# Delta rule of a hybrid decoder layer: jobs merged by estimated length, element-wise jobs also beside the inner products and the transitions

## The chip, the cores and the metric

One core of a Trainium2 chip runs the whole layer as one program. The metric is the device time of one execution in microseconds (us); lower is better.

## The reference, cut to what matters

The layer has two SwiGLU half-steps, an input projection, latent attention, RWKV-7 time mixing, a gated merge and an embedding term, for 1024 prompt tokens and 8 x 4 sample tokens. The change touches the RWKV-7 part alone, which the reference writes as a scan over tokens with a 64 x 64 state per head:

```
def step(S, inp):
    rt, wt, kt, vt, at, bt = inp
    sa = jnp.einsum("bhvk,bhk->bhv", S, at)
    S = S * wt[:, :, None, :] + sa[..., None] * bt[:, :, None, :] + vt[..., None] * kt[:, :, None, :]
    return S, jnp.einsum("bhvk,bhk->bhv", S, rt)
...
y, s_new = _wkv_scan(s0.astype(jnp.float32), rh, hd(decay), kh, vh, -kk, kk * ah)
mu = jnp.mean(y, axis=-1, keepdims=True)
var = jnp.mean(jnp.square(y - mu), axis=-1, keepdims=True)
y = ((y - mu) * lax.rsqrt(var + GN_EPS)).reshape(b, s, RWKV_DIM) * lw["rwkv_ln_w"] + lw["rwkv_ln_b"]
```

Before it, k, r, v, the decay, the gate and the normalised key direction are made by element-wise work and small products with weights. After it come the group norm, a bonus term and the gate.

## The kernel before, in words

The program is a row of phases, one behind the other; all that is spoken of here is `rwkv_phase` (from line 2106). It doesn't scan token by token. The 512 channels are four pairs of heads (128 partitions each), the 1056 tokens are nine tiles of 128 (the ninth holds the 32 sample tokens), and three tiles of one pair are a **group**. There are 12 groups (`NI`), two of 384 tokens and one of 288 in each pair.

What is done for a group is cut into named **jobs**, in four lists:

- `ahead_of(i)`: the element-wise preparation of group i, 17 jobs. Products with small weights run on PE and are taken from PSUM by ACT (`w`, `a`, `g`) or DVE (`norm`, `rksum`). The others are whole-group operations of 128x384: `mix_k` (three on DVE: L2515, L2518, L2538), `scan` (L2542), `mix_r`, `kp`, `kt` (L2559, and L2560 for `rk`, which the PE job `rksum` waits for), `ar_r` (L2564), `kn` (L2567, L2569), `ar_a` (L2572, and L2574 for `bt`). ACT takes the exponentials (`exp`), and POOL a share of `scan`, `mix_v`, `kt` and `ar_a`.
- `start_of(i)` and `rest_of(i)`: the products inside a chunk, for the three tiles in turn. `turn` transposes four tensors (L2706, out by ACT). `products` are the inner products (L2711, L2716; DVE masks them, L2603 and L2605). `seed` adds the identity (L2527, DVE). Four levels of `off` (PE L2725, DVE L2608, a "step") and `grow` (PE L2732 and L2735, DVE L2613) build the inverse of a triangular matrix. `nv` and `gh` follow (PE L2741 and L2748, out by ACT), then `rgy` (DVE L2619, ACT `y_in`), the transitions `trans` (PE L2765, DVE L2627) and `add` (PE L2771 and L2773).
- `chain_of(i)`: four steps a tile that hand the state on (`chain`, PE L2786, DVE L2636), and the output `y` (PE L2663, DVE L2645).
- `after_of(i)`: the group norm: `mean` (PE L2693, DVE L2592), `ysq`, `var`, `yroot`, `yscale` (L2577) and `ygate` (three operations on POOL).

`spread` is one more kind: three operations on POOL for a tile (L2402 twice, L2410), which spread rows over chunks for `trans` and `add`.

One list, `jobs`, sets the order. Every engine walks through that list and does its own part of each job, so all queues follow one order, and no engine skips a job that waits. In the turn of group i stand: the start and the rest of group i, the chain of group i - 1, the preparation of group i + 1 and the norm of group i - 2. The lists are put together by `merged(x, more)`, which spreads the second list evenly over the first, by count. PSUM has eight banks here: `y` has one of its own, and each other PE job takes the next of seven, so that a job waits until the one seven before it has been taken out of its bank.

```
out = []
for n, item in enumerate(x):
    out += [item] + more[n * len(more) // len(x):(n + 1) * len(more) // len(x)]
return out
```

Of the kernel before, what the change touches and what calls it, by code (L numbers as in the profile page):

```python
# [2105 lines left out]
def rwkv_phase(nc, env, masks, lw, lg, proj, shift, params, lora_w, not_start, state_in, yb_dram,  # L2106
# [10 lines left out]
    LEVELS, GT, BANKS, HB = 4, 3, 7, P // 2  # L2117
# [5 lines left out]
    with Phase(nc) as ctx:  # L2123
        def sb(n, shape):
            return ctx.enter_context(nc.sbuf_tensor(f"rw_{n}", shape, F32))
# [10 lines left out]
        bt, kt, bh, kh, v = (sb(n, [P, GT, GC]) for n in ("bt", "kt", "bh", "kh", "v"))  # L2136
        g_out, bonus = sb("g_out", [P, 4, GC]), sb("bonus", [P, 4, GC])
        e_c = sb("e_c", [P, GT, 16])
        y, y_sq, y_inv = sb("y", [P, 2, GC]), sb("y_sq", [P, GC]), sb("y_inv", [P, GC])
# [5 lines left out]
        gh = sb("gh", [P, GT, 2, P])  # L2145
        rg, y_in = sb("rg", [P, GT, P]), sb("y_in", [P, GT, P])
        b_exp, k_exp = sb("b_exp", [P, 16, P]), sb("k_exp", [P, 16, P])
        decay, trans, add = (sb(n, [P, 16, 64]) for n in ("decay", "trans", "add"))
# [22 lines left out]
        def halves(t):  # L2171
            return 1 if t % NTILE == NTILE - 1 else 2
# [7 lines left out]
        def tiles_of(i):  # L2180
            return range(i * GT, (i + 1) * GT)

        def start_of(i):
            g = tiles_of(i)
            first = [("turn", t, 0) for t in g]
            first += [("products", t, h) for t in g for h in range(2)]
            first += [("seed", t, 0) for t in g]
            for lv in range(LEVELS):
                first += [("off", t, lv) for t in g] + [("grow", t, lv) for t in g]
            return first + [("nv", t, 0) for t in g] + [("gh", t, 0) for t in g]  # L2190

        def rest_of(i):
            g = tiles_of(i)
            rest = [("rgy", t, a) for t in g for a in range(halves(t))]
            return rest + [("trans", t, 0) for t in g] + [("add", t, 0) for t in g]

        def chain_of(i):
            chain = []
            for t in tiles_of(i):
                n = 1 if t % NTILE == NTILE - 1 else P // CHUNK  # L2200
                chain += [("chain", t, c) for c in range(n)] + [("y", t, 0)]
            return chain
# [5 lines left out]
        def ahead_of(i):  # L2208
            return [(kind, i, 0) for kind in AHEAD] if i < NI else []

        def after_of(i):
            return [(kind, i, 0) for kind in AFTER] if 0 <= i < NI else []

        def spread_of(i):
            return [("spread", t, 0) for t in tiles_of(i)]

        def merged(x, more):

            out = []
            for n, item in enumerate(x):  # L2220
                out += [item] + more[n * len(more) // len(x):(n + 1) * len(more) // len(x)]
            return out

        jobs = ahead_of(0)
        for i in range(NI):
            beside = merged(ahead_of(i + 1), after_of(i - 2)) if i + 1 < NI else after_of(i - 2)
            now = merged(start_of(i), chain_of(i - 1)) if i else start_of(i)
            jobs += merged(now, spread_of(i) + beside) + rest_of(i)
        jobs += merged(chain_of(NI - 1), after_of(NI - 2)) + after_of(NI - 1)

        NO_PE = ("mix_k", "scan", "sq", "mix_r", "exp", "mix_v", "root", "kp", "kt", "ar_r", "kn", "ar_a", "ysq",
# [791 lines left out]
```

## Time and profile before

| | |
|---|---|
| median of 3 runs | 3797.13 us (3793.44 to 3805.7) |
| the profiled execution | 3798.92 us, of which the span of its instructions is 3797.1 |
| mean granted TensorE clock in it | 0.944 of full speed |
| PE busy | 3436.2 us (90%) |
| DVE busy | 1678.9 us (44%) |
| ACT busy | 935.5 us (25%) |
| POOL busy | 428.2 us (11%) |

A row of the timeline has the start, the duration, the engine, the line of the kernel, what is written and read, how many instructions are merged in it, and in brackets how long the engine had been idle and whom it waited for. PE is the matmul engine, DVE the vector engine, ACT the scalar engine, POOL the GpSimd engine. A granted clock of 1.0 is 2.4 GHz, one of 0.5 is 1.2 GHz. The phase spoken of takes the time from about 2070 to 2553 us of the span.

### The profile page before, as it was taken

What the parts mean: (1) busy time and instruction counts of PE and PEld (TensorE: products, weight loads), DVE (VectorE), ACT (ScalarE), POOL (GpSimd) and SP (SyncE); (2) the same over time, 40 slices, a digit from 0 to 9 for tenths busy, and PEclk for the clock granted to TensorE, in tenths of its full rate; (3) what the DMA queues carried; (4) which work ended last, traced back from release to release, by engine and by line L of the source; (5) the groups of instructions that cost most, each with busy time, mean ns of one, the idle gap of its engine ahead of it and who ended that gap; (6) DMA issues with size and microseconds to landing.
All of it is one profiled execution on the core that took longest, in us unless ns stands there. A gap on an engine that the chain in (4) does not pass through costs nothing. (4 is left out here: it accounts for less than half of the span.)

```text
span 3797.1 us, 69816 instructions
## 1 busy us (share of the span) xinstructions
PE 3436.2 (90%) x29021; PEld 3071.1 (81%) x29021; DVE 1678.9 (44%) x2939; ACT 935.5 (25%) x1619; POOL 428.2 (11%) x452
## 2 busy tenths in 40 slices
PE   7999999979999799979994888878979999999877
PEld 6999999978999646756663676768969999999866
DVE  3343343353222245435443777755243344344454
ACT  3111111121001104534442333324241111111231
POOL 0000000020000000033331444430010000000112
PEclk9999999989999898989996899989989999999988
DMA  2111111123222300056553010004131011011032
GB/s 104 35 55 45 40 50 45 40 78 115 90 90 90 123 2 13 9 190 206 195 201 86 14 32 25 16 32 175 35 130 50 35 52 49 34 52 47 24 139 99
DMA packets 118587, 279.27 MB, mean 74 GB/s; under 512 B 45876, under 2 KB 56948, under 8 KB 117780
## 3 DMA queue, kind: packets, MB, share of 16 engines
q1 hardware_dynamic: 99892, 199.87, 15.7%
q0 software_dynamic: 18432, 75.51, 5.8%
q8 instruction: 212, 3.47, 0.4%
q14 instruction: 51, 0.42, 0.0%
HBM read 231.41 MB, written 43.80 MB: 72 GB/s over the span
## 5 line engine op out<-in xcount | busy, mean ns | idle before, releaser
L79 PE MATMUL f_psg<-f_u_hi,f_w_hi 128*128 128x352 f32 x1056 | 348.7, 330 | 46.1 <-DVE f_u_lo L359 23.0
L590 DVE TENSOR_TENSOR c_x<-c_x,f_psd 128x352 f32<-128x352 f32 x480 | 246.2, 519 | 317.0 <-PE f_psd L81 317.0
L79 PE MATMUL f_psd<-f_hid_hi,f_w_hi 128*128 128x352 f32 x1056 | 349.8, 331 | 18.2 <-DVE c_x L590 9.8
L475 ACT ACTIVATE f_w_hi<-f_raw 128x1024 fp32r<-128x1024 f32 x132 | 136.8, 1054 | 912.6 <-PE f_psd L81 352.0
L80 PE MATMUL f_psg<-f_u_lo,f_w_hi 128*128 128x352 f32 x1056 | 343.5, 325 | 0.0
L81 PE MATMUL f_psg<-f_u_hi,f_w_lo 128*128 128x352 f32 x1056 | 343.4, 325 | 0.0
L79 PE MATMUL f_psu<-f_u_hi,f_w_hi 128*128 128x352 f32 x1056 | 341.6, 323 | 0.4 <-DVE f_w_lo L479 0.4
L80 PE MATMUL f_psd<-f_hid_lo,f_w_hi 128*128 128x352 f32 x1056 | 341.3, 323 | 0.0
L81 PE MATMUL f_psd<-f_hid_hi,f_w_lo 128*128 128x352 f32 x1056 | 340.9, 323 | 0.0
L80 PE MATMUL f_psu<-f_u_lo,f_w_hi 128*128 128x352 f32 x1056 | 339.1, 321 | 0.0
L81 PE MATMUL f_psu<-f_u_hi,f_w_lo 128*128 128x352 f32 x1056 | 338.7, 321 | 0.0
L479 DVE TENSOR_TENSOR f_w_lo<-f_raw,f_w_hi 128x1024 fp32r<-128x1024 f32 x132 | 161.6, 1238 | 361.2 <-ACT f_w_hi L475 361.2
L79 PE MATMUL in_ps<-in_u_hi,inw_hi 128*128 128x352 f32 x864 | 284.3, 329 | 12.3 <-DVE in_u_lo L359 8.9
L81 PE MATMUL in_ps<-in_u_hi,inw_lo 128*128 128x352 f32 x864 | 282.0, 326 | 0.0
L80 PE MATMUL in_ps<-in_u_lo,inw_hi 128*128 128x352 f32 x864 | 280.5, 325 | 0.0
L79 PEld LDWEIGHTS f_psg<-f_u_hi,f_w_hi 128*128 128x128 f32 x1056 | 202.4, 192 | 58.2 <-DVE f_u_lo L359 30.0
L118 POOL TENSOR_TENSOR n_total<-n_total,n_sq 128x1056 f32<-128x1056 f32 x18 | 44.5, 2470 | 1687.4 <-ACT n_sq L111 1687.4
L79 PEld LDWEIGHTS f_psd<-f_hid_hi,f_w_hi 128*128 128x128 f32 x1056 | 199.3, 189 | 35.0 <-DVE c_x L590 20.2
L80 PEld LDWEIGHTS f_psg<-f_u_lo,f_w_hi 128*128 128x128 f32 x1056 | 202.9, 192 | 0.0
L81 PEld LDWEIGHTS f_psg<-f_u_hi,f_w_lo 128*128 128x128 f32 x1056 | 202.2, 192 | 0.0
L80 PEld LDWEIGHTS f_psd<-f_hid_lo,f_w_hi 128*128 128x128 f32 x1056 | 199.7, 189 | 0.0
L81 PEld LDWEIGHTS f_psd<-f_hid_hi,f_w_lo 128*128 128x128 f32 x1056 | 199.6, 189 | 0.0
(403 smaller groups left out, 7178.6 us busy)
## 6 DMA issues: line engine op xcount, KB each, us to landing
f_raw<-in_ffn_gu SPq DMA_DIRECT2D x88, 512.0 KB, 4.2
f_raw<-in_ffn_d SPq DMA_DIRECT2D x44, 512.0 KB, 3.8
proj<-in_out SPq DMA_DIRECT2D x36, 528.0 KB, 2.9
inw_raw<-in_w_in_units SPq DMA_DIRECT2D x36, 512.0 KB, 3.9
h<-c_x SPq DMA_DIRECT2D x24, 528.0 KB, 2.9
c_x<-proj SPq DMA_DIRECT2D x16, 528.0 KB, 4.3
mgw_raw<-in_merge_units SPq DMA_DIRECT2D x16, 512.0 KB, 4.6
plw_raw<-in_ple_units SPq DMA_DIRECT2D x8, 640.0 KB, 3.9
```

The lines of the kernel that those rows point to most:

```text
L79: pe.matmul(out, w_hi, x_hi, start=start, stop=False)
L80: pe.matmul(out, w_hi, x_lo, start=False, stop=False)
L81: return pe.matmul(out, w_lo, x_hi, start=False, stop=stop)
L118: eng.tensor_tensor(total, total, self.buf.sq[:, c % 2, :], ALU.add).then_inc(self.added, 1)
L475: act.activation(w_hi[:, u % 3, :], raw[:, u % 3, :], ACT.Copy).then_inc(hi_done, 1)
L479: dve.tensor_tensor(w_lo[:, u % 3, :], raw[:, u % 3, :], w_hi[:, u % 3, :], ALU.subtract).then_inc(lo_done, 1)
L590: dve.tensor_tensor(a, a, ps_d[:, n % 2, 0:TB], ALU.add).then_inc(added, 1)
```

## The change

Three things change, all in the order of the list. `merged` spreads the second list over the first by **estimated length** (the table `COST`), not by count: an item of the second list follows as soon as the share of the first list's length that has passed covers it. The jobs `rgy` and `trans` (the list `rest[:sums]`) are now part of the list over which `spread`, the preparation and the norm are laid; before, they followed as a block with `add`. And the norm is spread over the preparation by length too.

```diff
+        COST = dict(turn=3, products=8, seed=5, off=4, grow=6, nv=2, gh=3, rgy=3, trans=5, add=5, chain=4, y=4, w=5, a=5,
+                    mix_k=20, scan=10, g=8, sq=1, mix_r=12, norm=6, exp=1, mix_v=6, root=1, kp=10, kt=15, rksum=6,
+                    ar_r=6, kn=11, ar_a=19, mean=6, ysq=1, var=1, yroot=1, yscale=6, ygate=1, spread=1)
+
+        def weight(x):
+            return sum(COST[job[0]] for job in x)
+
         def merged(x, more):
 
-            out = []
-            for n, item in enumerate(x):
-                out += [item] + more[n * len(more) // len(x):(n + 1) * len(more) // len(x)]
-            return out
+            out, n = [], 0
+            for m, item in enumerate(x):
+                out.append(item)
+                share = weight(x[:m + 1]) * weight(more) / weight(x)
+                while n < len(more) and weight(more[:n + 1]) <= share:
+                    out.append(more[n])
+                    n += 1
+            return out + more[n:]
 
         jobs = ahead_of(0)
         for i in range(NI):
             beside = merged(ahead_of(i + 1), after_of(i - 2)) if i + 1 < NI else after_of(i - 2)
+            rest = rest_of(i)
+            sums = len(rest) - GT
             now = merged(start_of(i), chain_of(i - 1)) if i else start_of(i)
-            jobs += merged(now, spread_of(i) + beside) + rest_of(i)
+            jobs += merged(now + rest[:sums], spread_of(i) + beside) + rest[sums:]
         jobs += merged(chain_of(NI - 1), after_of(NI - 2)) + after_of(NI - 1)
```

In the changed kernel every line below these stands 13 further down (L2527 is L2540 there).

**DVE at the seeds of the fourth group (tiles 9 to 11).** Before:

```order
L2527 TENSOR_TENSOR rw_xx<-rw_xx,c_ident_half 128x256 x2
L2515 TENSOR_TENSOR rw_k<-rw_padded 128x384
L2518 SCALAR_TENSOR_TENSOR rw_k<-rw_k,rw_par,rw_padded 128x384
L2538 TENSOR_SCALAR rw_kk<-rw_k,rw_par 128x384
L2636 TENSOR_TENSOR rw_s<-rw_ps,rw_add 128x64
L2527 TENSOR_TENSOR rw_xx<-rw_xx,c_ident_half 128x256
L2592 SCALAR_TENSOR_TENSOR rw_y<-rw_ps,rw_y 128x384
L2608 TENSOR_TENSOR rw_step<-rw_ps,c_level 128x128 x2
L2542 SCALAR_TENSOR_TENSOR rw_cum<-rw_starts,rw_sg 128x384
L2636 TENSOR_TENSOR rw_s<-rw_ps,rw_add 128x64
L2608 TENSOR_TENSOR rw_step<-rw_ps,c_level 128x128
L2613 TENSOR_TENSOR rw_xx<-rw_xx,rw_ps 128x256 x3
```

The same place now:

```order
L2528 TENSOR_TENSOR rw_k<-rw_padded 128x384
L2531 SCALAR_TENSOR_TENSOR rw_k<-rw_k,rw_par,rw_padded 128x384
L2551 TENSOR_SCALAR rw_kk<-rw_k,rw_par 128x384
L2649 TENSOR_TENSOR rw_s<-rw_ps,rw_add 128x64
L2540 TENSOR_TENSOR rw_xx<-rw_xx,c_ident_half 128x256 x2
L2555 SCALAR_TENSOR_TENSOR rw_cum<-rw_starts,rw_sg 128x384
L2540 TENSOR_TENSOR rw_xx<-rw_xx,c_ident_half 128x256
L2649 TENSOR_TENSOR rw_s<-rw_ps,rw_add 128x64
L2621 TENSOR_TENSOR rw_step<-rw_ps,c_level 128x128 x3
L2626 TENSOR_TENSOR rw_xx<-rw_xx,rw_ps 128x256
L2658 TENSOR_TENSOR rw_y<-rw_ps,rw_y_in 128x128
L2626 TENSOR_TENSOR rw_xx<-rw_xx,rw_ps 128x256
```

`mix_k` now stands ahead of all three seeds and `scan` between the second and the third; the steps and the first `grow` have no whole-group operation between them. The norm's `mean` (L2592) has left this place for the next level.

**PE at the same place**, from the last chain step among the inner products to the first `grow`. Before:

```order
L2786 MATMUL rw_ps<-rw_s,rw_trans 64x64 x2
L2663 MATMUL rw_ps<-rw_rg,rw_s 64x32 x2
L2693 MATMUL rw_ps<-rw_y,c_block_ones 128x384
L2725 MATMUL rw_ps<-rw_xx,rw_prod 64x64 x8
L2786 MATMUL rw_ps<-rw_s,rw_trans 64x64 x2
L2725 MATMUL rw_ps<-rw_xx,rw_prod 64x64 x4
L2679 MATMUL rw_ps<-c_lg,rw_lora 128x384
L2732 MATMUL rw_ps<-rw_step,rw_xx 64x64 x2
L2735 MATMUL rw_ps<-rw_xx,rw_step 64x64 x2
```

Now:

```order
L2799 MATMUL rw_ps<-rw_s,rw_trans 64x64 x2
L2676 MATMUL rw_ps<-rw_rg,rw_s 64x32 x2
L2799 MATMUL rw_ps<-rw_s,rw_trans 64x64 x2
L2738 MATMUL rw_ps<-rw_xx,rw_prod 64x64 x4
L2692 MATMUL rw_ps<-c_lg,rw_lora 128x384
L2738 MATMUL rw_ps<-rw_xx,rw_prod 64x64 x8
L2745 MATMUL rw_ps<-rw_step,rw_xx 64x64 x2
L2748 MATMUL rw_ps<-rw_xx,rw_step 64x64 x2
```

The product of `g` (L2679, now L2692) stood between the last `off` and the first `grow`, and now follows the first `off`. The product of `mean` (L2693) is gone from here.

**DVE at the end of the fourth group**, from the sample tile's chain step to the next group. Before:

```order
L2639 TENSOR_TENSOR rw_s<-rw_ps,rw_add 128x512
L2567 TENSOR_TENSOR rw_kk<-rw_kk 128x384
L2569 TENSOR_TENSOR rw_a_in<-rw_kk,rw_a_in 128x384
L2572 SCALAR_TENSOR_TENSOR rw_ar<-rw_kk,rw_sg 128x3x128
L2574 TENSOR_TENSOR rw_bt<-rw_a_in,rw_cum 128x384
L2645 TENSOR_TENSOR rw_y<-rw_ps,rw_y_in 128x32
L2619 TENSOR_TENSOR rw_rg<-rw_ps,rw_ar 128x64 x6
L2627 TENSOR_TENSOR rw_trans<-rw_ps,rw_decay 128x256 x3
L2636 TENSOR_TENSOR rw_s<-rw_ps,rw_add 128x64
L2603 TENSOR_TENSOR rw_prod<-rw_ps,c_strict 128x256
```

Now:

```order
L2652 TENSOR_TENSOR rw_s<-rw_ps,rw_add 128x512
L2580 TENSOR_TENSOR rw_kk<-rw_kk 128x384
L2582 TENSOR_TENSOR rw_a_in<-rw_kk,rw_a_in 128x384
L2658 TENSOR_TENSOR rw_y<-rw_ps,rw_y_in 128x32
L2632 TENSOR_TENSOR rw_rg<-rw_ps,rw_ar 128x64 x6
L2640 TENSOR_TENSOR rw_trans<-rw_ps,rw_decay 128x256
L2585 SCALAR_TENSOR_TENSOR rw_ar<-rw_kk,rw_sg 128x3x128
L2587 TENSOR_TENSOR rw_bt<-rw_a_in,rw_cum 128x384
L2640 TENSOR_TENSOR rw_trans<-rw_ps,rw_decay 128x256 x2
L2590 TENSOR_TENSOR rw_y<-rw_y,rw_y_inv 128x384
L2616 TENSOR_TENSOR rw_prod<-rw_ps,c_strict 128x256
```

`ar_a` (two operations) now follows the first transition, and `yscale` the last; the next group's first inner product comes ahead of the first chain step.

## Rows read from the trace of the kernel before

**Rows 1.** The page's first line

```profile
span 3797.1 us, 69816 instructions
```

**Rows 2.** Busy us (instructions) in the phase: PE, PEld, DVE, ACT, POOL; clock, DMA

```profile
2130.00:2560.00 430.00, 361.62 (x7777) 295.14 (x7769) 310.00 (x921) 147.16 (x361) 175.93 (x192) 0.91 0.09 22
```

**Rows 3.** The inner products on DVE, six a group: first and last start

```profile
L2603 DVE TENSOR_TENSOR rw_prod<-rw_ps,c_strict x72: 410/414/426, 2093.9 to 2507.6; 128x256 f32<-128x256 f32 x72
```

**Rows 4.** DVE's waits, 2126 to 2503 us: total, times, longest

```profile
DVE rw_s L2636 <- PE rw_ps L2786: 29.1, 8, 4.1
DVE rw_prod L2603 <- PE rw_ps L2716: 22.6, 19, 5.2
DVE rw_xx L2613 <- PE rw_ps L2735: 17.9, 24, 1.6
```

**Rows 5.** Waits of PE and its weight loads, same stretch

```profile
PE rw_ps L2693 <- DVE rw_rk L2560: 8.3, 10, 1.1
...
PEld rw_ps L2765 <- ACT rw_y_in L2503: 4.0, 7, 1.0
```

**Rows 6.** Timeline of DVE, start and first level of the fourth group

```profile
2203.55 0.42 DVE L2603 TENSOR_TENSOR rw_prod<-rw_ps,c_strict 128x256 f32<-128x256 f32 x1 [5.20 <-PE rw_ps L2716]
...
2207.63 1.64 DVE L2527 TENSOR_TENSOR rw_xx<-rw_xx,c_ident_half 128x256 f32<-128x256 f32 x2
2209.19 1.39 DVE L2515 TENSOR_TENSOR rw_k<-rw_padded 128x384 f32<-128x384 f32 x1
...
2211.97 0.42 DVE L2527 TENSOR_TENSOR rw_xx<-rw_xx,c_ident_half 128x256 f32<-128x256 f32 x1
2212.30 0.55 DVE L2592 SCALAR_TENSOR_TENSOR rw_y<-rw_ps,rw_y 128x384 f32<-128x384 f32 x1
2212.77 0.48 DVE L2608 TENSOR_TENSOR rw_step<-rw_ps,c_level 128x128 f32<-128x128 f32 x2
2213.17 0.94 DVE L2542 TENSOR_TENSOR_SCAN rw_cum<-rw_starts,rw_sg 128x384 f32<-128x384 f32 x1
...
2215.62 0.42 DVE L2613 TENSOR_TENSOR rw_xx<-rw_xx,rw_ps 128x256 f32<-128x256 f32 x1 [1.19 <-PE rw_ps L2735]
2216.47 0.93 DVE L2613 TENSOR_TENSOR rw_xx<-rw_xx,rw_ps 128x256 f32<-128x256 f32 x2 [0.43 <-PE rw_ps L2735]
```

**Rows 7.** Timeline of PE at the same place

```profile
2207.82 0.91 PE L2693 MATMUL rw_ps<-rw_y,c_block_ones 128*128 128x384 f32 x2
...
2212.20 0.33 PE L2786 MATMUL rw_ps<-rw_s,rw_trans 64*64 64x64 f32 x4 [2.34 <-DVE rw_s L2636]
...
2212.91 1.61 PE L2679 MATMUL rw_ps<-c_lg,rw_lora 128*128 128x384 f32 x2
```

**Rows 8.** Timeline of POOL: the last tile's spread in that group

```profile
2207.77 1.22 POOL L2402 TENSOR_TENSOR rw_b_exp<-rw_tok,c_in_chunk 128x512 f32<-128x512 f32 x1
...
2210.13 0.92 POOL L2410 TENSOR_TENSOR rw_decay<-c_ident_half,rw_e_c 128x256 f32<-128x256 f32 x1
```

**Rows 9.** Single microseconds, columns as in rows 2: two low stretches of the clock

```profile
2172.00:2173.00 1.00, 0.35 (x10) 0.22 (x5) 0.96 (x2) 0.00 (x0) 0.47 (x1) 0.51 0.00 0
2178.00:2179.00 1.00, 1.00 (x27) 1.00 (x26) 0.57 (x2) 0.98 (x2) 0.82 (x2) 0.58 0.00 0
2213.00:2214.00 1.00, 1.00 (x2) 0.38 (x2) 1.00 (x3) 0.00 (x0) 0.00 (x0) 0.50 0.00 0
2216.00:2217.00 1.00, 1.00 (x32) 1.00 (x32) 0.47 (x3) 1.00 (x1) 0.76 (x1) 0.80 0.00 0
```

**Rows 10.** Timeline of DVE, end of that group and start of the next

```profile
2233.01 1.36 DVE L2574 TENSOR_TENSOR rw_bt<-rw_a_in,rw_cum 128x384 f32<-128x384 f32 x1
...
2240.65 0.22 DVE L2636 TENSOR_TENSOR rw_s<-rw_ps,rw_add 128x64 f32<-128x64 f32 x1 [4.10 <-PE rw_ps L2786]
2241.32 0.42 DVE L2603 TENSOR_TENSOR rw_prod<-rw_ps,c_strict 128x256 f32<-128x256 f32 x1 [0.45 <-PE rw_ps L2716]
```

**Rows 11.** All seeds of the phase: busy time, mean ns of one

```profile
L2527 DVE TENSOR_TENSOR rw_xx<-rw_xx,c_ident_half 128x256 f32<-128x256 f32 x36 | 36.6, 1048 | 0.0
```

## The prediction

> **What bounds the kernel now.** I read the page's first line for the span, then busy time in the phase, then who waits for whom, then the timelines of DVE, PE and POOL through one group (the fourth, tiles 9 to 11). The span is 3797.1 us [rows 1]; the profiled execution took 3798.9, so 1.8 us lie around it, and the median of the runs is 3797.1. All sums below are changes to the profiled execution, and I put them on the median unchanged: 1.8 us between the two is inside the spread of three runs. No more than the phase of the delta rule can move, and it is small. The first inner product of the first group starts at 2093.9, the last group's sixth at 2507.6 [rows 3]. With six to a group these are 12 groups and 11 turns, some 37 us each. The fourth group, from 2203.55 [rows 6] to the next one's first product at 2241.32 [rows 10], takes 37.8.
>
> Neither engine is full: of 430 us in the steady part PE is busy for 361.6 and DVE for 310.0 [rows 2]. They wait for each other in turn. A group has three parts, and in each another engine is the last to be ready:
>
> - **From the inner products to the seeds DVE is behind.** Products, seeds and `mix_k` run back to back from 2207.63 to 2212.30 [rows 6], and meanwhile PE sits 2.34 us for a state from DVE [rows 7].
> - **At the first level PE is behind.** After the third seed it has the last `off` and then `g` (1.61 us, at 1.2 GHz) ahead of the first `grow` [rows 7, 9]; DVE waits 1.19 and 0.43 us for the grows [rows 6].
> - **From `rksum` to the next group's products PE is behind.** It first waits for `rk` (8.3 us in ten groups [rows 5]), and then works through `nv`, `gh`, `rgy`, `trans`, `add` and the transposes. DVE ends the transitions 4.10 us before it can go on [rows 10]. Over ten groups such waits for chain and product come to 29.1 and 22.6 us [rows 4].
>
> So there is a hole of 4 to 5 us a group on DVE, which the change fills with `ar_a` and `yscale`. But PE sets the end of that stretch, and work taken off DVE ahead of a stretch in which PE is behind shortens it only where PE waited for DVE.
>
> **The change, term by term, for one group.** Counts of instructions stay; only their order moves.
>
> - *`g` after the first `off`: -1.2.* Its two matmuls now run while DVE still has a seed, `scan` and another seed to do. DVE's 1.19 us ahead of the first `grow` go [rows 6]. At best the wait for the second goes too: -1.62; at worst nothing, if PE gets to `g` late.
> - *`mix_k` and `scan` ahead of the last seed: +0.2.* Before, the third seed ended 8.84 us after the first product (2203.55 to 2212.39). Now: products 4.08 (up to 2207.63), `mix_k` with a state 2.78 (2209.19 to 2211.97), three seeds at 0.42, `scan` 0.94 [rows 6]. That is 9.06, 0.2 later. `scan` no longer stands ahead of the first `grow`, but there DVE waited anyway. This takes the seeds at their free duration; if the first two still need 1.64 as now, it is +1.0, and if the subtraction of `mix_k` also loses the difference between 1.39 and 0.55 (another 128x384 operation [rows 6]), it is -0.6.
> - *`mean` inside the second level: +0.55* on DVE [rows 6]. Now PE's part of it (0.91 [rows 7]) lies where PE has nothing else; if PE is the later one at that level, +0.91; if DVE has slack there, 0.
> - *`ar_r` ahead of the last grows, `kt` ahead of two steps: +0.1.* One operation of 128x384 (0.55) comes into the stretch that `gh` waits for, two steps (0.48 [rows 6]) leave the one that `rksum` waits for. Bounds: -0.48 and +1.36, the dearest operation of this shape [rows 10].
> - *`ar_a` behind the first transition: -0.4.* Its last part, `bt`, takes 1.36 us just ahead of `rgy` on DVE [rows 10], and PE's weight loads waited 4.0 us in seven of ten groups for what ACT copies after it [rows 5]. Bounds 0 and -1.0, the longest of these waits. Behind `bt` the next group's transposes wait; PE has the `add` matmuls up to then, so this costs nothing. If that cover were gone, it would be `bt` itself, 1.36.
> - *First product ahead of the first chain step: -0.4.* The product was taken out 0.67 us behind the state [rows 10]; now it comes first, and some of it is given back as the state comes later. Bounds 0 and -0.67.
> - *`yscale` behind the transitions: 0.* It lies in the 4.10 us hole [rows 10]. POOL's `ygate` follows it and stands ahead of the next `spread`; if that made `spread` late, it would be the term on the seeds again.
>
> The sum is -1.2 + 0.2 + 0.55 + 0.1 - 0.4 - 0.4 = **-1.15 us a group, -12.7 over 11 turns**. From the profiled 3798.9 that gives 3786, from the median **3784**.
>
> **A rule against the trace.** The 36 seeds took 36.6 us, 1.05 each [rows 11], where a free one takes 0.42 (2211.97 [rows 6]). In the fourth group the dear ones, and the dear subtraction of `mix_k`, lie inside POOL's `spread` (2207.77 to 2211.05 [rows 8]); the seed after its end is cheap. If all were free, that is 36 x (1.05 - 0.42) = 22 us over 12 groups, 1.8 a group. My sum has taken 0.8 of it. The Trainium skill, SBUF - State Buffer, section "Who interferes with whom", says that a DVE instruction with two SBUF inputs contends with a GpSimd instruction that reads SBUF, and that the later one fully blocks. By that rule the loss belongs to whichever such operation meets POOL, not to the seeds: the trace agrees for the subtraction (1.39). It speaks for a rival in each direction, below.
>
> **The rivals.**
>
> - *No net gain: 3798.* DVE's total work per group is the same. If it is behind through all levels, the wait that `g` leaves is taken by the next thing DVE lacks. Without that term the sum is +0.05 a group, 0.5 in all. For it: DVE is busy 310 of 430 us [rows 2], nearly all outside the hole. Against: the waits of 1.19 and 0.43 stand in the trace.
> - *Slower: PE is left empty ahead of the seeds and then runs at 1.2 GHz for longer: 3814.* With `mix_k` ahead of all seeds PE has 2.78 us more without an `off`. Already now the granted clock falls in each group after such a pause: from 2172 to 2178.5 in the third group, from 2213 to about 2216.4 in the fourth [rows 9]. If the longer stretch became the rule, 3 us more at half rate cost 1.5 us, and `g`, run at 1.2 GHz, would still be ahead of the grows: -1.15 + 1.2 + 1.5 = +1.55 a group, +17 in all. It turns the sign as soon as it costs more than 1.15 us a group. The Trainium skill, TensorE: Matmul & The Clock Gate, Part 1, says that the clock is throttled by default and that activity releases it, which is how these rows look. Against it: in the third group the pause is already long.
> - *The contention goes altogether: 3773.* The remaining 1.0 us a group (1.8 less the 0.8 counted) is 11 more. This is what the rule would give if the seeds and the subtraction both came after POOL's end. Against: `mix_k` starts at about 4.1 us, inside the `spread`, whichever way the seeds go.
> - *The order does not do it, since `ygate` holds POOL: 3793.* `spread` starts later behind `ygate`, the seeds meet it again, and +0.8 a group takes back 9 us.
>
> **How the numbers follow.** 0.3% of 3797 is 11.4 us, about what a measurement of this kernel can tell from no change. Forecast 0.40, all of it counted as faster; no net gain 0.22 and `ygate` 0.08, both within 0.3%; slower 0.18; contention gone 0.12, faster. That makes faster 0.52, same 0.30, slower 0.18. All the good bounds together are -1.62 - 0.6 - 0.48 - 1.0 - 0.67 = -4.4 a group, -48; all the bad ones 1.0 + 0.91 + 1.36 = +3.3, +36. They won't all come together, and 2 in 10 may be left out: I take **3752 to 3812**, which holds the bounds for the most part and all rivals but the upper part of the slower one. The likeliest case has 3765 to 3790 for its own range.
>
> **What would show it.** After, if right: `g` (now L2692) no longer ahead of a wait of DVE for the first `grow`; the seeds (L2540) below 0.7 us in the mean; PE's weight loads of `trans` no longer waiting for `y_in`; DVE's hole at the group's end 1 to 2 us shorter by `ar_a` and `yscale`, with `add` following `trans` as before; turns of 36 us. Wrong, if the granted clock in the phase falls below 0.91, if PE waits longer for the seeds than it saves after them, or if `rksum` waits longer for `rk`.

## The result, and the profile after

The changed kernel takes **3809.95 us** (median of 19 runs) against 3802.33 us for the kernel before (19 runs on the same chip); the ratio is 1.0022, 95% interval 1.0014 to 1.0031. It is slower, by some 8 us, where 3784 was forecast. That is less than the 0.3% within which the prediction spoke of no change, but the interval leaves no change out.

The profiled execution was a long one, and only a part of its length belongs to the change. The first row is the page's first line, the second the masking of the inner products (L2603 is now L2616), from the view of one line:

```profile
span 3815.4 us, 69816 instructions
```

```profile
L2616 DVE TENSOR_TENSOR rw_prod<-rw_ps,c_strict x72: 410/424/425, 2097.6 to 2517.9; 128x256 f32<-128x256 f32 x72
```

From the first to the last of these 72 products it is 420.3 us, and was 413.7 [rows 3]: 6.6 us more in eleven turns. Behind the last product come 1297.5 us of the span, before 1289.5, though almost all of that is other phases; in the kernels below this part varies by some us with the execution. So I take the total from the medians, and the traces only for where in the phase the time is.

The contention did go at the seeds, from 36.6 us [rows 11] to 17.2, and on the whole page DVE's busy time fell from 1678.9 to 1663.3 us. The group of the seeds, from the view of groups of instructions, and the phase in the columns of rows 2:

```profile
L2540 DVE TENSOR_TENSOR rw_xx<-rw_xx,c_ident_half 128x256 f32<-128x256 f32 x36 | 17.2, 512 | 0.0
```

```profile
2130.00:2560.00 430.00, 370.30 (x7900) 302.86 (x7896) 297.20 (x923) 151.69 (x364) 167.38 (x188) 0.91 0.09 20
```

The granted clock of the stretch is 0.91 as before [rows 2]; DVE is busy for some 13 us less in it. Nothing of this reached the end. The waits from 2126 to 2510 us say where it went:

```profile
DVE rw_prod L2616 <- PE rw_ps L2729: 51.2, 30, 4.4
...
PE rw_ps L2738 <- DVE rw_xx L2540: 28.3, 7, 5.1
...
DVE rw_xx L2626 <- PE rw_ps L2748: 14.8, 32, 2.2
...
DVE rw_step L2621 <- PE rw_ps L2738: 10.3, 9, 1.2
...
PE rw_ps L2706 <- DVE rw_rk L2573: 2.3, 4, 0.7
```

Before, DVE waited 22.6 us in 19 places for inner products and 29.1 in 8 for the chain in front of them [rows 4], 51.7 in all. Now it is 51.2 for the products, three times a group, and 4.6 more for the chain, although the hole at a group's end holds `ar_a` and `yscale`. The long wait has become shorter, 4.42 us ahead of the fourth group in place of 5.20 [rows 6], and short ones have come up behind it. DVE in that group (columns as in rows 6):

```profile
2210.34 0.42 DVE L2616 TENSOR_TENSOR rw_prod<-rw_ps,c_strict 128x256 f32<-128x256 f32 x1 [4.42 <-PE rw_ps L2729]
...
2211.88 0.42 DVE L2616 TENSOR_TENSOR rw_prod<-rw_ps,c_strict 128x256 f32<-128x256 f32 x1 [0.92 <-PE rw_ps L2729]
...
2212.99 0.23 DVE L2649 TENSOR_TENSOR rw_s<-rw_ps,rw_add 128x64 f32<-128x64 f32 x1 [0.48 <-PE rw_ps L2799]
2213.66 0.42 DVE L2616 TENSOR_TENSOR rw_prod<-rw_ps,c_strict 128x256 f32<-128x256 f32 x1 [0.45 <-PE rw_ps L2729]
...
2215.92 1.10 DVE L2528 TENSOR_TENSOR rw_k<-rw_padded 128x384 f32<-128x384 f32 x1
...
2218.41 0.75 DVE L2540 TENSOR_TENSOR rw_xx<-rw_xx,c_ident_half 128x256 f32<-128x256 f32 x2
2219.07 0.95 DVE L2555 TENSOR_TENSOR_SCAN rw_cum<-rw_starts,rw_sg 128x384 f32<-128x384 f32 x1
2219.94 0.40 DVE L2540 TENSOR_TENSOR rw_xx<-rw_xx,c_ident_half 128x256 f32<-128x256 f32 x1
...
2221.90 0.72 DVE L2621 TENSOR_TENSOR rw_step<-rw_ps,c_level 128x128 f32<-128x128 f32 x2 [1.23 <-PE rw_ps L2738]
2223.18 0.42 DVE L2626 TENSOR_TENSOR rw_xx<-rw_xx,rw_ps 128x256 f32<-128x256 f32 x1 [0.56 <-PE rw_ps L2748]
```

and on PE:

```profile
2210.65 0.48 PE L2688 MATMUL rw_ps<-c_lw,rw_lora 64*128 64x384 f32 x1
...
2211.77 0.91 PE L2690 MATMUL rw_ps<-c_lw,rw_lora 64*128 64x384 f32 x2
...
2218.63 0.48 PE L2799 MATMUL rw_ps<-rw_s,rw_trans 64*64 64x64 f32 x4 [3.13 <-DVE rw_s L2649]
2218.97 0.69 PE L2738 MATMUL rw_ps<-rw_xx,rw_prod 64*64 64x64 f32 x8
2219.59 1.65 PE L2692 MATMUL rw_ps<-c_lg,rw_lora 128*128 128x384 f32 x2
2221.16 1.12 PE L2738 MATMUL rw_ps<-rw_xx,rw_prod 64*64 64x64 f32 x16
```

and the granted clock over that place (columns as in rows 2):

```profile
2217.00:2223.00 6.00, 4.37 (x49) 3.19 (x50) 4.18 (x12) 0.90 (x2) 3.15 (x4) 0.50 0.01 3
```

Three things stand there. **First**, `w` and `a` (L2688, L2690) now run on PE behind the first and the second inner product, the place in which DVE has nothing but these products to do: it waits 0.92 and 0.45 us, and the six products are out 5.58 us after the first began (2210.34 to 2215.92), where it was 4.08. **Second**, PE is then empty for 3.13 us, where it was 2.34 [rows 7]. **Third**, `g` (L2692) takes 1.65 us between the first `off` and the others, at 1.2 GHz: the wait of DVE that stood at the first `grow`, 1.19 us [rows 6], stands at the second step, 1.23, and a second one of 0.56 is left at the `grow`. The third seed ends 10.0 us after the first product (2220.34), where it was 8.84.

Behind that place this group catches up. The first `grow` comes 12.84 us after the first product, where it was 12.07, `rksum` begins at 24.46 us, where it was 24.21, and the next group's first product comes at 37.93 us, where it was 37.77:

```profile
2234.80 0.88 PE L2706 MATMUL rw_ps<-rw_rk,c_block_ones 128*128 128x384 f32 x2 [0.66 <-DVE rw_rk L2573]
```

```profile
2248.27 0.42 DVE L2616 TENSOR_TENSOR rw_prod<-rw_ps,c_strict 128x256 f32<-128x256 f32 x1 [3.33 <-PE rw_ps L2729]
```

So the fourth group shows what the new order does, but not where the 6.6 us are. Turn by turn the changed kernel is 0.2 to 2.2 us longer in nine of the eleven turns and shorter in two, by 0.3 us and, in the tenth, by 2.8; in that turn the mean granted clock was 0.87 in the kernel before and 0.95 after.

### The profile page after: what moved, and what is told of

Its sections match the earlier page's. It is cut to its first block and busy times, and to the rows that moved or that the text cites. A ratio compares the mean times of both kernels' runs of the same rounds, so it can differ in the third digit from the quotient of the medians.

```text
span 3815.4 us, 69816 instructions
## 1 busy us (share of the span) xinstructions
PE 3446.8 (90%) x29021; PEld 3075.9 (81%) x29021; DVE 1663.3 (44%) x2939; ACT 937.9 (25%) x1619; POOL 421.4 (11%) x452
## 5 line engine op out<-in xcount | busy, mean ns | idle before, releaser
L118 POOL TENSOR_TENSOR n_total<-n_total,n_sq 128x1056 f32<-128x1056 f32 x18 | 44.4, 2469 | 1694.2 <-ACT n_sq L111 1694.2
L79 PEld LDWEIGHTS f_psu<-f_u_hi,f_w_hi 128*128 128x128 f32 x1056 | 199.0, 188 | 0.8 <-DVE f_w_lo L479 0.8
```

The lines of the kernel that those rows point to most:

```text
L79: pe.matmul(out, w_hi, x_hi, start=start, stop=False)
L118: eng.tensor_tensor(total, total, self.buf.sq[:, c % 2, :], ALU.add).then_inc(self.added, 1)
```

## The experiments

Each moves single jobs in the list, in the kernel before or in the changed one, by a helper put behind the list; line numbers grow by the lines added.

```diff
+        def behind(job, mark):
+            jobs.remove(job)
+            jobs.insert(jobs.index(mark) + 1, job)
+
+        for i in range(NI - 1):
+            t0, t1, t2 = tiles_of(i)
+            ...
```

All ratios are to the kernel before, run beside them. "Phase" is from the first to the last inner product in the one profiled execution; behind it stand the time for which PE is busy in the phase, as the profile models it, and the mean granted clock there. The rest of the phase PE is idle.

| order | label | median, us | ratio, 95% interval | phase | PE busy | clock |
|---|---|---|---|---|---|---|
| before | (as it is) | 3802.3 | 1 | 413.7 | 356.1 | 0.92 |
| changed | (as it is) | 3810.0 | 1.0022 (1.0014 to 1.0031) | 420.3 | 362.2 | 0.92 |
| before | `ends_only` | 3800.1 | 1.0003 (0.9991 to 1.0014) | 414.0 | 357.8 | 0.91 |
| changed | `length_only` | 3834.6 | 1.0095 (1.0078 to 1.0112) | 449.3 | 372.5 | 0.90 |
| changed | `w_a_later` | 3801.5 | 1.0009 (0.9999 to 1.0019) | 412.2 | 356.2 | 0.92 |
| changed | `mix_k_later` | 3806.9 | 1.0018 (1.0009 to 1.0027) | 419.2 | 368.7 | 0.90 |
| before | `w_a_early` | 3808.7 | 1.0015 (1.0002 to 1.0028) | 421.7 | 367.5 | 0.91 |
| before | `g_first_off` | 3798.0 | 0.9991 (0.9978 to 1.0003) | 410.3 | 360.8 | 0.90 |
| before | `g_gap` | 3798.4 | 0.9989 (0.9975 to 1.0003) | 406.7 | 356.4 | 0.92 |
| changed | `w_a_g` | 3800.8 | 1.0003 (0.9992 to 1.0015) | 407.4 | 355.2 | 0.92 |
| changed | `warm` | 3804.9 | 1.0000 (0.9988 to 1.0013) | 408.6 | 365.2 | 0.95 |
| before | `rksum_only` | 3801.0 | 0.9998 (0.9986 to 1.0009) | 406.5 | 353.7 | 0.92 |
| before | `g_rksum` | 3782.2 | 0.9960 (0.9946 to 0.9973) | 393.2 | 345.2 | 0.96 |
| changed | `changed_rksum` | 3804.5 | 1.0012 (0.9997 to 1.0028) | 416.0 | 360.4 | 0.92 |
| changed | `mix_k_hole` | 3785.8 | 0.9956 (0.9938 to 0.9973) | 399.0 | 359.9 | 0.92 |
| changed | `all_moved` | 3792.8 | 0.9975 (0.9964 to 0.9987) | 401.7 | 359.4 | 0.93 |
| changed | `all_warm` | 3792.8 | 0.9971 (0.9958 to 0.9984) | 395.2 | 362.1 | 0.96 |
| before | `hole_before` | 3783.3 | 0.9960 (0.9947 to 0.9974) | 396.0 | 355.1 | 0.92 |
| changed | `hole_w_a` | 3789.4 | 0.9971 (0.9957 to 0.9984) | 400.7 | 363.3 | 0.92 |
| before | `hole_g_rksum` | **3762.5** | **0.9898** (0.9882 to 0.9914) | 373.2 | 342.1 | 0.96 |

The phase in the kernel before, the changed one, `w_a_later`, `g_first_off`, `g_rksum` and `hole_g_rksum` (columns as in rows 2):

```profile
2093.90:2507.60 413.70, 356.13 (x7670) 291.03 (x7664) 313.48 (x922) 152.06 (x369) 174.60 (x192) 0.92 0.09 21
2097.60:2517.90 420.30, 362.16 (x7682) 294.35 (x7682) 297.72 (x924) 154.32 (x369) 168.08 (x192) 0.92 0.09 21
2094.60:2506.80 412.20, 356.18 (x7670) 290.37 (x7664) 303.38 (x924) 153.99 (x369) 170.22 (x192) 0.92 0.09 21
2098.40:2508.70 410.30, 360.75 (x7670) 297.37 (x7664) 314.59 (x922) 154.96 (x369) 174.70 (x192) 0.90 0.09 21
2099.00:2492.20 393.20, 345.19 (x7670) 284.83 (x7664) 312.12 (x922) 154.20 (x369) 174.76 (x192) 0.96 0.10 22
2100.80:2474.00 373.20, 342.06 (x7671) 283.19 (x7664) 316.34 (x923) 155.60 (x369) 171.59 (x193) 0.96 0.10 23
```

One execution of each is profiled, and like groups of one execution can differ by 2.8 us (below), so single phases are good to some us only.

### The two parts of the change apart

`ends_only` fills the hole in the old order; `length_only` merges by length, but over the old lists.

```diff
+            if i + 1 < NI:
+                behind(("ar_a", i + 1, 0), ("trans", t0, 0))
+            if i > 1:
+                behind(("ygate", i - 2, 0), ("trans", t2, 0))
+                behind(("yscale", i - 2, 0), ("trans", t2, 0))
```

```diff
-            jobs += merged(now + rest[:sums], spread_of(i) + beside) + rest[sums:]
+            jobs += merged(now, spread_of(i) + beside) + rest
```

> The order of before, with only ar_a behind the first transition and yscale and ygate behind the last: the part of the change that fills DVE's hole at a group's end. Theory A (work moved into the hole is worth what it takes off the stretch ahead of rgy, since PE waits there for y_in and for DVE): -0.4 to -1.0 us a group, 3790 to 3797 against 3802, and the loss of the change comes from the other part. Theory B (PE is behind in that stretch, so nothing is gained): 3800 to 3804. Theory C (ar_a behind the transition holds the next group's transposes, or ygate holds spread): 3806 or more.

> Merged by length as in the changed kernel, but over the old lists: ar_a and yscale stay ahead of rgy. If the merge by length is what loses (w and a among the inner products on PE, mix_k ahead of all seeds), it is as slow as the changed kernel or slower, 3810 to 3816. If the loss comes from filling the hole, it is 3795 to 3802.

Filling the hole alone is worth nothing (1.0003); merging by length alone costs 0.95%, some 36 us. The parts don't add up: with the merge by length, laying the second list over `rgy` and `trans` too, which also fills the hole, is worth the difference to the changed kernel, 0.73%. For over the shorter list every job of the preparation stands earlier, not only `ar_a` and `yscale`: in the fourth group `mix_k` ahead of the last inner product and `scan` ahead of all seeds. DVE there:

```profile
2212.88 1.28 DVE L2531 SCALAR_TENSOR_TENSOR rw_k<-rw_k,rw_par,rw_padded 128x384 f32<-128x384 f32 x1
...
2214.76 0.41 DVE L2616 TENSOR_TENSOR rw_prod<-rw_ps,c_strict 128x256 f32<-128x256 f32 x1
...
2215.43 0.94 DVE L2555 TENSOR_TENSOR_SCAN rw_cum<-rw_starts,rw_sg 128x384 f32<-128x384 f32 x1
2216.29 2.50 DVE L2540 TENSOR_TENSOR rw_xx<-rw_xx,c_ident_half 128x256 f32<-128x256 f32 x3
```

Its first product is at 2207.16, so the seeds end 11.6 us into the group, where it was 8.84: what DVE does early there delays what PE waits for.

### `w` and `a`, from both sides

In the changed kernel they go back to where PE had them; in the kernel before they are put where the change puts them.

```diff
+            behind(("w", i + 1, 0), ("products", t1, 1))
+            behind(("a", i + 1, 0), ("products", t2, 1))
```

```diff
+            behind(("w", i + 1, 0), ("products", t0, 0))
+            behind(("a", i + 1, 0), ("products", t0, 1))
```

> The changed kernel with the products of w and a put back where PE had them before: w behind the second tile's inner products, a behind the third's. Theory A (these two matmul pairs of 0.91 us, run while DVE waits for inner products, delay DVE by 1.5 us a group): first seed about 1.3 us earlier, 12 to 16 us less than the changed kernel, 3794 to 3798. Theory B (what counts is mix_k ahead of the seeds, and the products' delay is made up while PE is empty ahead of the seeds): within 3 us of the changed kernel, 3807 to 3813.

> The order of before with one thing of the change: w behind the first inner product of the group and a behind the second. Theory A (that is what the changed kernel loses by): the inner products take 1.5 us longer a group, 6 to 12 us over before, 3807 to 3813 against 3801. If w and a cost only together with mix_k ahead of all seeds: 3799 to 3803.

The move takes 0.13% off the changed kernel and puts 0.15% on the kernel before; in the phase it is 8.1 us less and 8.0 us more. By the medians that is 5 to 6 of the 8 us that the change loses. The intervals of `w_a_later` and of the changed kernel touch each other (the upper end of `w_a_later` is 1.0019), so the size is known to a few us only; the sign agrees both ways.

How the place of the two products becomes time is shown only in part. The changed kernel is 0.3 to 1.7 us longer than `w_a_later` in ten of the eleven turns. PE's idle time in the phase hardly differs (58.1 and 56.0 us); its busy time does, 362.2 against 356.2, at a clock of 0.92 in both. Why the same matmuls keep PE busy for longer, these runs don't show. `w_a_early` is 2.9 us longer than the kernel before in the first, the fourth and the seventh turn, and within 1.6 us of it in the others. In its fourth group the products take 5.57 us, as in the changed kernel, and the third seed ends only 0.5 us later than before; but PE is busy for 36.1 us of the turn in place of 33.3, at a mean clock of 0.87 in place of 0.95.

The products of `w_a_later` are out 3.8 us into its fourth group again. But it is then no faster than before, although its seeds stay cheap (18.6 us for the 36). What POOL's `spread` had cost at the seeds it now costs at `mix_k`: in the fourth group the two together take 4.65 us, in the kernel before 4.72. In its fourth group the three operations of `mix_k` took

```profile
2207.52 0.87 DVE L2537 TENSOR_TENSOR rw_k<-rw_padded 128x384 f32<-128x384 f32 x1
2208.42 1.28 DVE L2540 SCALAR_TENSOR_TENSOR rw_k<-rw_k,rw_par,rw_padded 128x384 f32<-128x384 f32 x1
2209.74 1.08 DVE L2560 TENSOR_SCALAR rw_kk<-rw_k,rw_par 128x384 f32<-128x384 f32 x1
```

while POOL worked on

```profile
2207.93 1.35 POOL L2424 TENSOR_TENSOR rw_b_exp<-rw_tok,c_in_chunk 128x512 f32<-128x512 f32 x1
2209.25 1.35 POOL L2424 TENSOR_TENSOR rw_k_exp<-rw_tok,c_in_chunk 128x512 f32<-128x512 f32 x1
```

That is 3.23 us for `mix_k`; the same two kinds of operation for `r`, away from the `spread`, took 0.55 and 0.62 in this group, and the last one 0.42 in the kernel before, behind the `spread`'s end. The Trainium skill, SBUF - State Buffer, section "Who interferes with whom", says that `tensor_scalar` too can contend with GpSimd, in a mode that uses both ports; the 1.08 us of the last row agrees.

### `mix_k` behind the second seed again

```diff
+            behind(("mix_k", i + 1, 0), ("seed", t1, 0))
```

> The changed kernel with mix_k put back behind the second seed. Theory A (mix_k ahead of all seeds leaves PE empty for 3.1 us and at 1.2 GHz up to the first grow): PE's pause ahead of the seeds shrinks by 1 us or more, 8 to 15 us less than the changed kernel, 3795 to 3802, although the seeds meet POOL's spread again. Theory B (the seeds lose to the spread what the pause gives back): within 4 us of the changed kernel.

1.0018 against 1.0022: the number is theory B's, its reason is not. In the fourth group seeds and `mix_k` together take 3.58 us (3.52 in the changed kernel), and the third seed ends 10.05 us after the first product (10.00), so the seeds lose nothing on balance. The first `grow` comes 1.07 us earlier, and over the phase PE is idle for 50.5 us in place of 58.1. But it is busy for 368.7 in place of 362.2, at a clock of 0.90 in place of 0.92: what the shorter pause gave went into matmuls at the lower clock.

### `g`

In the kernel before, behind the first `off` (the prediction's first term, alone), or behind `a`, ahead of PE's pause; in the changed kernel with `w` and `a` put back, behind `a`; and there with the product done three times, to keep PE at work through the pause.

```diff
+            behind(("g", i + 1, 0), ("off", t0, 0))
```

```diff
+            behind(("g", i + 1, 0), ("a", i + 1, 0))
```

```diff
                     elif kind == "g":
+                        for _ in range(2):
+                            pe.matmul(bank[:, 0:w], lora[:, 2, of], lg[:, cols], start=True, stop=True)
```

> The order of before with one product moved: g behind the first off instead of behind the last, as the prediction's first term has it. Theory A (the prediction: its two matmuls run while DVE still has seeds to do, and DVE's wait for the first grow goes): -1.2 us a group, 3786 to 3790 against 3801. Theory B (from the first off on PE has no pause, so g only changes its place in a row of matmuls that are all needed, and the steps wait instead of the grow): 3799 to 3803.

> The order of before with g behind a, that is ahead of the pause in which PE waits for the seeds. Theory B (PE bounds all from the first off on; only work taken into that pause saves anything): -0.9 to -1.6 us a group, 3783 to 3791. If DVE bounds the levels, or if the pause is shorter than g in most groups, 3797 to 3802.

> The changed kernel with w and a put back behind inner products, as in w_a_later, and g behind a, ahead of PE's pause, which is 3.3 us there in the fourth group. Theory B: 1.2 to 1.6 us a group less than w_a_later (3801.5), 3783 to 3789. If the 1.2 GHz stretch behind the pause is what costs, and g in the pause shortens it, up to 3 us a group less, 3768 to 3780. If DVE bounds, as w_a_later.

> w_a_g with the product of g done three times in PE's pause ahead of the seeds (the last one counts; the two before it are overwritten). Theory K (what keeps the early g from paying is the fall of the granted clock to 0.5 behind the pause, worth 2.8 us in the two like groups of mix_k_hole that took 34.3 and 37.1 us): the clock stays at 1.0 through the first level, 1.5 to 2.8 us a group less than w_a_g (3800.8), 3770 to 3785. If the clock does not matter or does not stay up: 3799 to 3804. If the two more products are late: over 3805.

None of the four is surely different from the kernel before; `g_first_off` gave 3 us where the term says 13. Yet the term itself came. Its fourth group begins at 2207.3, and the first `grow` is 10.8 us into it, where it was 12.1; over the phase PE is idle for 49.6 us in place of 57.6. At `rksum` 0.9 us of the 1.3 were left (23.3 us into the group for 24.2), and behind it all of them were lost, for the next group begins 38.4 us after this one, before 37.8:

```profile
2230.69 1.18 PE L2701 MATMUL rw_ps<-rw_rk,c_block_ones 128*128 128x384 f32 x2 [1.14 <-DVE rw_rk L2568]
```

```profile
2230.00:2231.00 1.00, 0.31 (x1) 0.30 (x2) 0.94 (x4) 0.00 (x0) 0.00 (x0) 1.00 0.00 0
2231.00:2232.00 1.00, 1.00 (x6) 0.20 (x6) 0.09 (x1) 0.00 (x0) 0.00 (x0) 0.57 0.06 16
2232.00:2233.00 1.00, 1.00 (x22) 1.00 (x22) 0.91 (x4) 0.00 (x0) 0.00 (x0) 0.50 0.00 0
```

PE waits for `rk` as it did, 8.4 us in ten groups for 8.3 [rows 5], and behind that wait the granted clock is now 0.5, 1.2 GHz, for some three microseconds, so that `rksum` and the `nv` behind it run at half rate. In the kernel before it stayed at 1.0 there (the row of `rksum` is in the last section). In `w_a_g` the first `grow` of the fourth group came 1.1 us earlier than in `w_a_later`, and the median not. `warm` has the clock at 0.95 over the phase, where `w_a_g` has 0.92, so the falls did become fewer; but with the added products PE is busy for 365.2 us in place of 355.2, and nothing was gained. In its fourth group the clock still falls, at the first `grow`s:

```profile
2214.10:2216.50 2.40, 2.40 (x44) 2.28 (x42) 1.89 (x5) 0.00 (x0) 1.00 (x2) 0.50 0.01 3
```

### `rksum` out of the way

`rksum` is needed late. Behind the last `nv` its `rk` is there long before PE comes to it.

```diff
+            behind(("g", i + 1, 0), ("off", t0, 0))
+            behind(("rksum", i + 1, 0), ("nv", t2, 0))
```

`rksum_only` and `changed_rksum` have the second line alone, in the kernel before and in the changed one.

> g_first_off with the product rksum behind the last nv, where rk has long been made. Theory R (the gain of g went into PE's wait for rk, up to 1.1 us, and into rksum at 1.2 GHz behind it): the other 0.8 us a group come, 3787 to 3791. Theory B (PE is full from the levels on and the order inside them is worth nothing): as g_first_off, 3796 to 3801. If bonus, now later on DVE, holds gh: over 3803.

> The order of before with one move: rksum behind the last nv; g stays ahead of the first grow. If the two moves are separate terms: -12 us, 3786 to 3790 against 3799. If g's gain is stored up in the wait for rk, and rksum alone takes only the wait that was there before (8.3 us in ten groups): 3789 to 3793. If rksum earns nothing without g: 3796 to 3801.

> The changed kernel with rksum behind the last nv. Its wait for rk is 2.3 us in ten groups, so by that wait alone 2 to 3 us less than the changed kernel, 3803 to 3807. If rksum among the last levels costs PE more than the wait shows (0.91 us of matmuls ahead of the last grows, for which DVE waits), about 0.9 us a group less, 3796 to 3801.

Alone, `g` gave 0.09% and `rksum` 0.02%, neither to be told from nothing; together they give **0.40%**, 16 us, more than theory R had (3782 for 3787 to 3791). The rows of the product in `g_first_off`, in `g_rksum` and in the kernel before (shortest, median and longest ns, first to last):

```profile
L2701 PE MATMUL rw_ps<-rw_rk,c_block_ones x18: 406/780/980, 2155.1 to 2457.4; 128*128 128x384 f32 x12, 128*128 128x288 f32 x6
```

```profile
L2702 PE MATMUL rw_ps<-rw_rk,c_block_ones x20: 406/486/590, 2151.6 to 2479.1; 128*128 128x384 f32 x12, 128*128 128x288 f32 x8
```

```profile
L2693 PE MATMUL rw_ps<-rw_rk,c_block_ones x20: 406/486/844, 2151.7 to 2493.3; 128*128 128x384 f32 x12, 128*128 128x288 f32 x8
```

The median is 780 ns in `g_first_off`, 486 in `g_rksum`, and 486 also in the kernel before, where PE waits for `rk` just as long. So it is not the wait that makes `rksum` dear but the low clock behind it, and in most groups that came only once `g` had moved; `rksum` behind the last `nv` takes away both. The phase of `g_rksum` is 20.5 us shorter than before, of which 10.9 are PE's busy time for the same matmuls, at a clock of 0.96 in place of 0.92, and 9.6 its idle time. Neither move alone raised the clock (0.90 and 0.92). The clock of the whole execution says the same: 0.947 to 0.949 in the five runs of `g_rksum`, 0.941 to 0.946 in the twelve of the kernel before beside them.

`changed_rksum` is 0.1% under the changed kernel, not to be told from it: there PE waits for `rk` only 2.3 us, so little is to be had. `rksum_only` has a phase 7 us shorter than before, but its profiled execution, 3793.7 us, was one of its shortest, 7 us under its median; the wait for `rk` is gone in it, and what takes its place in the usual run isn't shown.

### `mix_k` in the hole

With `ar_a` and `yscale` in it, the hole still has 3.3 us. `mix_k` of the group after next fits there, and leaves the stretch between the products and the steps.

```diff
+            if i + 2 < NI:
+                behind(("mix_k", i + 2, 0), ("yscale", i - 2, 0) if i > 1 else ("ar_a", i + 1, 0))
```

`mix_k_hole` has this on `w_a_later`, `hole_w_a` on the changed kernel as it is, `hole_before` on `ends_only`; `all_moved` is `mix_k_hole` with `g` behind `a`, `all_warm` the same with the product of `g` three times.

> w_a_later with the mix_k of the group after next in DVE's hole at a group's end, behind yscale, where 3.3 us are left; none stands ahead of the seeds any more. Theory B (the pause of PE ahead of the seeds is the only time to be had): the pause of 3.3 us shrinks to under 1, -2 to -3 us a group against w_a_later, 3770 to 3782. Theory T (POOL's spread then meets all three seeds, and the products, at twice their duration): half of it, 3785 to 3792. Theory C (the hole is not free, since the next transposes or products wait behind it): 3800 or more.

> ends_only with the mix_k of the group after next in the hole as well, so the order of before, by count, with three jobs moved. Theory P (what pays is DVE's work between the inner products and the first step; the merge by length gives nothing): within 4 us of mix_k_hole, 3782 to 3790. If the merge by length gives something once DVE is relieved: 3792 to 3798.

> The changed kernel with only mix_k moved into the hole; w and a stay among the inner products. Theory A (each group pays for w and a on PE whatever follows): 6 us over mix_k_hole, 3789 to 3795. If their cost was hidden in the time DVE needs for mix_k, so that it grows once mix_k is gone: 3795 to 3802. If it is gone with it: 3783 to 3788.

> mix_k_hole with g behind a as well, ahead of what is left of PE's pause. Theory B (work into the pause, and mix_k out of DVE's way): 0.9 us a group less than mix_k_hole (3785.8), 3773 to 3779; with the clock at 1.0 in more groups up to 20 less, 3765. If g only takes the wait to rksum, as in g_gap: 3783 to 3788.

> all_moved with the product of g done three times, as in warm. Theory K: every group like the one of 34.3 us, 10 to 25 us less than mix_k_hole (3785.8), 3761 to 3776. If the products beyond the first delay the offs, which the shorter pause makes possible: 3786 to 3800.

`mix_k` in the hole gives 0.4% in either order, 0.9956 and 0.9960: the merge by length adds nothing to it. What it gives is idle time of PE: in `hole_before` PE is busy for 355.1 us of the phase (356.1 before) and idle for 40.9 (57.6), at the same clock. The seeds, which now meet the `spread`, take 43.8 us there, more than the 36.6 before [rows 11], and the order is faster all the same. `w` and `a` among the products seem to cost their 0.15% there too (0.9971), but the intervals overlap. `g` ahead of the pause did not help: `all_moved` came out 7 us above `mix_k_hole`, a miss, with intervals that overlap, and `all_warm` likewise. Why a good place for `g` in one order is none in the other, I can't say from these runs. Two groups of `mix_k_hole` with the same order, the fourth and the seventh, show how much hangs on the clock:

```profile
2207.30:2241.60 34.30, 31.04 (x718) 25.11 (x714) 29.82 (x82) 14.56 (x34) 15.56 (x18) 1.00 0.08 24
2315.60:2352.70 37.10, 33.91 (x720) 27.37 (x716) 29.97 (x83) 14.65 (x35) 15.64 (x18) 0.91 0.07 22
```

DVE does the same work in both; PE is busy for 2.87 us more in the second, at 0.91 in place of 1.00, and the group is 2.8 us longer.

### The best order

The count order with the three moves that pay: `mix_k` (and `ar_a`, `yscale`) in the hole, `g` behind the first `off`, `rksum` behind the last `nv`.

> hole_before with g behind the first off and rksum behind the last nv, as in g_rksum. If the three moves add up: 25 us under before, 3774 to 3780. If g's gain was only DVE's time ahead of the first grow, which mix_k in the hole gives back already: as hole_before, 3782 to 3790.

3762.5 us, 1.0% under the kernel before and 1.2% under the changed one, at least the sum of 0.40% and 0.40%, and below the 3774 to 3780 that were expected of the sum. Against `hole_before` its phase has 13.1 us less of PE's busy time, at a clock of 0.96 in place of 0.92, and 9.7 less of idle time; its seeds take 44.4 us. Its page's first line, its inner products and its fourth group (columns as in rows 2):

```profile
span 3762.6 us, 69816 instructions
```

```profile
L2619 DVE TENSOR_TENSOR rw_prod<-rw_ps,c_strict x72: 409/414/426, 2100.8 to 2474.0; 128x256 f32<-128x256 f32 x72
```

```profile
2200.90:2234.00 33.10, 31.73 (x743) 25.89 (x741) 29.58 (x83) 15.02 (x36) 15.28 (x18) 1.00 0.08 26
```

The group takes 33.1 us in place of 37.8; PE is busy for 31.7 of them, at 2.4 GHz throughout, and now bounds it nearly alone.

## Why the prediction was wrong

The time, 3810, lies inside the range (3752 to 3812) but on the other side of the forecast; that the range holds it is due to its width. The fourth group, which the prediction read, has its terms one behind the other:

| stretch of the fourth group | predicted, us | measured, us |
|---|---|---|
| first product to the end of the third seed | +0.2 | +1.16 (8.84 to 10.00) |
| on to the first `grow` (the term on `g`) | -1.2 | -0.39 (3.23 to 2.84) |
| on to the next group's first product (all other terms) | -0.15 | -0.61 (25.70 to 25.09) |
| the turn | -1.15 | +0.16 (37.77 to 37.93) |

By its own steps:

- **What failed first is a move that it didn't price.** The term *`mix_k` and `scan` ahead of the last seed* took the 4.08 us of the inner products over from before. The new list puts `w` and `a` on PE among those products, where DVE waits for each. That made them 5.58 us, 1.5 more in the fourth group. The rest of that term held: from the last product to the end of the third seed it is 4.42 us, and 4.98 were predicted. The order of PE was read at the `off`s and not at the products; on the kernel before alone this move costs 0.15%, and taken back in the changed kernel it leaves 1.0009.
- ***`g` after the first `off`, -1.2*:** a third of it came in the fourth group. This was the largest term, -13.2 over eleven turns where the whole sum was -12.7. `g` was to hide behind a seed, `scan` and another seed; but with `mix_k` ahead of all seeds the first `off` itself comes late, and `g`, at 1.2 GHz, holds the other two: DVE waits 1.23 us at the step and 0.56 at the `grow`, for 1.19 and 0.43 before. That is near the bound "nothing, if PE gets to `g` late". Even in the old order, where the 1.3 us did come, they were lost behind the wait for `rk`, at the low clock. The prediction had listed that wait, 8.3 us [rows 5], and its rival "No net gain" spoke of the next thing that is lacking; but neither the sum nor a rival had the clock fall behind that wait.
- **The seeds at their free duration:** right as a reading of the seeds (17.2 us for 36), wrong as a gain. The contention is with whatever DVE has in the `spread`'s time: in the changed kernel the subtraction of `mix_k` still takes 1.10 us, and in `w_a_later` all of `mix_k` pays, as the rule that was quoted allows. The fastest order has the dearest seeds, 44.4 us.
- ***`ar_a`* and *`yscale`*, -0.4 together:** 0 (`ends_only`). What the term was read from did go: PE's weight loads of `trans` wait for `y_in` 0.3 us in one of ten groups, before 4.0 in seven [rows 5]. The hole is smaller too, 3.33 us in place of 4.10, but the group ends no earlier, since PE sets that end. *The first product, -0.4*, no run has by itself.
- ***`mean`*, *`ar_r`* and *`kt`*, +0.65 together:** no run has them by themselves. From the first `grow` to `rksum`, the stretch that `mean` came into, the fourth group takes 11.62 us, before 12.14.
- **The rivals.** "No net gain" describes the kernel once `w` and `a` are put back (1.0009). "PE left empty" has the pause as it said, 3.13 us for 2.34, and in the fourth group the longer low stretch (mean clock 0.91 for 0.95); but over the phase the clock is 0.92 in both, and `mix_k_later`, with a shorter pause, gave almost nothing back. "Contention goes altogether" came true at the seeds, not at the subtraction, and gave nothing; "`ygate`" did not come, since the seeds are cheap.

## What to carry to other kernels

When two engines wait for each other in turn, price every item that a reordering puts into the queue of the engine that is waited for, also where the items are small: two products of 0.9 us each, put between products that the other engine waits for, cost 5 to 6 us, and the rest of the change gave nothing to set against them. Test removed waits in pairs: two that gave nothing alone gave 0.4% together, and with work moved into a hole 1.0%. Read idle and busy time of PE apart: a wait that is taken away can come back as matmuls at the lower clock (`g_first_off`: 8.0 us less idle, 4.6 more busy). Work that is moved pays where it leaves a stretch in which its own engine is the late one (`mix_k`), not merely where it fills idle time (`ar_a`).

## What the runs showed of the hardware

The same order of work ran at different granted clocks from group to group: 1.00 and 0.91 in two like groups of one execution (`mix_k_hole`), 2.8 us apart. And the same wait of PE for `rk`, about 1.1 us in the fourth group, was followed by 2.4 GHz in one order and by 1.2 GHz in another. In the kernel before `rksum` took 0.88 us behind it, in `g_first_off` 1.18 (its row stands above):

```profile
2227.76 0.88 PE L2693 MATMUL rw_ps<-rw_rk,c_block_ones 128*128 128x384 f32 x2 [1.07 <-DVE rw_rk L2560]
```

With the product of `g` done three times ahead of PE's pause the clock over the phase was 0.95 (`warm`) in place of 0.92 (`w_a_g`), and no time was saved: PE was busy for 365.2 us in place of 355.2. A `tensor_scalar` of 128x384 on DVE took 1.08 us beside POOL's `spread`, where the free one took 0.42.
